# Tiles 4 to 7 of the second norm transposed by DMAs instead of by TensorE

## What was changed

Tiles 4 to 7 of the second norm go by `dtr` where they went by `tr` and `tre`. All else follows from this one condition: the steps in the orders, who frees an `xnb` buffer, and what the FFN's products wait for.

```diff
 def turned_by_dma(i):
 
     which, b, t = i
-    return which == "1" and b > 0 or which == "2" and t >= 8
+    return which == "1" and b > 0 or which == "2" and t >= 4
```

## What the kernel has to compute

```python
def rms_norm(x, g):
    y = x * lax.rsqrt(jnp.mean(x * x, axis=-1, keepdims=True) + EPS)
    return y * g

# x: (16, 2048, 1024) float32, D_FF = 2816
h = rms_norm(x, norm1_g)
# ... gated convolution, forgetting attention, cross-attention on h, merged by sigmoid gates ...
x = x + merged @ w_o
h2 = rms_norm(x, norm2_g)                 # the second norm
gu = h2 @ w_ffn_in
x = x + (silu(gu[..., :D_FF]) * gu[..., D_FF:]) @ w_ffn_out
```

## The kernel as it stood

| | before |
|---|---|
| time, median of 3 runs | 3013.87 us |
| lowest, highest | 3012.1, 3410.92 us |
| the profiled execution's own time | 3004.88 us |
| its span, slowest core (core 4) | 3003.3 us |
| spans of all cores | 2991.6 to 3003.3 us |
| TensorE busy | 2900.7 us (97%) |
| ScalarE, VectorE busy | 43%, 34% |
| share of TensorE in the chain that ended last | 93% |
| mean granted TensorE clock, by core | 0.994 to 0.999 |

### One profiled run, no edit

How to read it: one execution, slowest core, us unless ns; L and a number is a source line. 1 busy time by engine, 2 the same in 40 slices (tenths; PEclk the granted TensorE clock), 3 DMA queues, 4 the chain that set the end, 5 groups by cost and what they waited for, 6 DMA issues and landing times.

```text
span 3003.3 us, 46110 instructions; the slowest of 8 cores (2991.6 to 3003.3 us)
## 1 busy us (share of the span) xinstructions
PE 2900.7 (97%) x15878; PEld 1421.6 (47%) x16194; DVE 1026.4 (34%) x1722; ACT 1287.6 (43%) x2194; POOL 210.0 (7%) x303
## 2 busy tenths in 40 slices
PE   6999999999999999999999999989999999999999
PEld 3555555444444444444445555544444444444444
DVE  3344444223343422122113444442333434221111
ACT  5677777233461432134116777761426514310110
POOL 1220000001000000000000000000010000000000
PEclk9999999999999999999999999999999999999999
DMA  8899310346223545575661211112552216444323
GB/s 173 106 114 119 37 22 1 43 70 80 33 36 43 189 119 137 157 198 126 140 120 22 29 15 22 22 22 29 82 66 29 50 29 219 119 127 151 106 81 102
DMA packets 238287, 254.50 MB, mean 85 GB/s; under 512 B 43594, under 2 KB 191216, under 8 KB 238064
## 3 DMA queue, kind: packets, MB, share of 16 engines
q0 software_dynamic: 169648, 153.65, 32.2%
q1 hardware_dynamic: 67488, 97.54, 11.4%
q10 hardware_dynamic: 928, 0.35, 0.1%
HBM read 293.99 MB, written 50.86 MB: 115 GB/s over the span
## 4 chain that ended last, share of the span: by engine, by line
PE 93%; issue 2%; DMA 2%; ACT 2%; DVE 1%; POOL 0%; ACTq 0%; DVEq 0%; POOLq 0%
PE bank L938 75%; PE bank_tr L938 6%; PE bank L1015 4%; PE bank L998 3%; PE bank L851 3%; DMA W<-w_in 1%; PE bank L1002 1%; PE bank_tr L851 1%; ACT pb L1151 1%; DMA W<-w_fo 1%; PE bank_tr L965 1%; PE bank L1023 0%; ACT tmp L1141 0%; DVE R L1301 0%; DMA W<-w_br_conv 0%
## 5 line engine op out<-in xcount | busy, mean ns | idle before, releaser
L938 PE MATMUL bank<-R,W 128*128 128x512 bf16 x4329 | 1034.8, 380 | 25.0 <-DVE VYC L1301 7.5
L938 PEld LDWEIGHTS bank<-R,W 128*128 128x128 bf16 x4424 | 426.5, 98 | 512.9 <-issue 32.7
L1151 ACT ACTIVATE pb<-bank,bias_all,key_scale 128x512 bf16<-128x512 f32 (+3 forms) x640 | 444.6, 711 | 184.7 <-PE bank L998 101.2
L938 PE MATMUL bank<-VYC,W 128*128 128x512 bf16 (+1 forms) x1576 | 363.9, 372 | 2.0 <-DMA W<-w_br_conv 0.4
L938 PE MATMUL bank<-R,VYC 128*128 128x512 bf16 x1438 | 326.6, 379 | 1.8
L1191 ACT ACTIVATE tmp<-bank 128x512 f32<-128x512 f32 x176 | 104.9, 597 | 474.6 <-PE bank L938 474.3
L1157 ACT ACTIVATE tmp<-bank 128x512 f32<-128x512 f32 x192 | 114.5, 597 | 441.0 <-PE bank L938 440.8
L1414 DVE TENSOR_TENSOR VYC<-bank,tmp 128x512 bf16<-128x512 f32 x176 | 121.8, 692 | 474.9 <-PE bank L938 402.8
L1015 PE MATMUL bank<-VYC,pb 128*128 128x129 bf16 x2176 | 227.5, 220 | 16.6 <-ACT pb L1151 14.7
L938 PEld LDWEIGHTS bank<-VYC,W 128*128 128x128 bf16 x1600 | 157.3, 98 | 180.6 <-issue 8.0
L1015 PEld LDWEIGHTS bank<-VYC,pb 128*128 128x128 bf16 x2176 | 170.1, 98 | 146.9 <-issue 36.6
(11 more groups left out here) (138 smaller groups left out, 2559.5 us busy)
## 6 DMA issues: line engine op xcount, KB each, us to landing
W<-w_in POOLq DMA_DIRECT2D x62, 512.0 KB, 9.1
xt<-x SPq DMA_DIRECT2D x52, 512.0 KB, 6.1
Q<-out SPq DMA_DIRECT2D x64, 256.0 KB, 3.3
out<-Q SPq DMA_DIRECT2D x64, 256.0 KB, 2.6
VYC<-w_fg POOLq DMA_DIRECT2D x24, 512.0 KB, 7.3
W<-w_fu POOLq DMA_DIRECT2D x22, 512.0 KB, 6.3
VYC<-w_fu POOLq DMA_DIRECT2D x22, 512.0 KB, 4.5
W<-w_fo POOLq DMA_DIRECT2D x22, 512.0 KB, 4.5
```

Of the source, the lines that this page charges most:

```text
L938: m = nc.tensor.matmul(out, lhsT=l, rhs=r, start=(i == 0), stop=(i == len(pairs) - 1))
L1151: act(out=pbs[place[step]][:, c0:512], in_=bank[place[("qk", k)]][:, c0:512], func=AF.Exp, scale=key_scales(h, j // 4)[:, j % 4:j % 4 + 1] ...
```

## Timing with the edit

The kernel now needs 0.9% more time.

| | before | after |
|---|---|---|
| time, median | 3012.98 us (4 runs) | 3036.08 us (4 runs) |
| ratio, 95% interval | | 1.009 [1.0074, 1.0105] |
| span, slowest core | 3003.3 us | 3034.3 us |
| span, mean of the 8 cores | 2997.7 us | 3025.4 us |

The change makes the kernel slower by 0.9%, about 27 us (the two medians differ by 23 us). Ratios here and all times and traces of the experiments leave out the executions, or the dies, that ran at a lower clock than the other die.

What follows compares the result with a forecast made beforehand. The prediction took TensorE to bound the stage: four 7 us landings and three 1.9 us links put tile 7 at 1058.9, needed at 1038.8, losing 20 us per batch, 40 us for both. Forecast 3052 us, range 3026 to 3084 us.

Steps and rivals of the forecast that it cites:

- TensorE bounds the stage without a gap: During the output projection TensorE is busy without a gap, one tile per 3.90 us, and goes straight into the FFN.
- nothing gives lost time back: After the wait at the FFN's start, nothing gives TensorE time back: 20 us lost per batch, 40 us for both.
- The saving: Eight transposes per tile leave TensorE: about 0.4 us for each of 8 tiles, 3 us in all, inside the wait.
- The loop: Ahead of the FFN, two xnb buffers and SyncE's queue make tiles go strictly one after the other: 20 us per batch.
- links of about 1.9 us: Between transpositions of tiles 4 to 7: normalize, issue load, issue transposition (1.28 + 0.34 + 0.3 us), three per batch.
- The landing: Each transposition of tiles 4 to 7 lands after an estimated 7 us; four per batch, 28 us.
- The forecast for 5 us landings: Alternative case for the transpositions ahead of the FFN: if each lands in 5 us, the loss is 24 us.
- The lower clock after the idle time: After TensorE's wait at the FFN, a lower clock could add some time; no size given.

## Review

### Why the prediction was right

The measured outcome is a loss of 27 us, 0.9%, and its main cause is a closed loop. With two buffers the normalization of tile t waits until the transposition of tile t-2 has landed, and in SyncE's order that transposition is issued only behind a load that waits for the normalization of tile t-1. So four landings (a landing is the time from a transfer's issue until its data are there) of about 5 us, that could have overlapped, follow each other. In the two batches TensorE waits 20.7 us for a landing and 4.3 us for VectorE, which the loop holds up: 25.0 us. Opened at either place, with four buffers or with the transposition ahead of the load, the kernel gets back 16.2 or 14.4 us of these waits, and the loss falls from 0.9% to 0.3%.

Point by point:

- That TensorE bounds the stage without a gap, and that nothing gives lost time back: right. Waits, the lower clock and the saved transposes add up to 26.9 us; the span, as the mean of the cores, grew by 27.7 us.
- The saving, "about 0.4 us" for each of 8 tiles: 0.45 us by the trace, 3.6 us in all. It can show only when the waits are taken away: with four buffers, each transposition right behind its own tile and the loads later, the kernel took 0.9987 [0.9972, 1.0001] of the time before, which has the size of the saving but is not clear of noise.
- The loop, with links of about 1.9 us (normalize, issue a load, issue the transposition) from one landing to the next issue: right; they took 1.92 to 1.93 us. One name in it was wrong: the load that waits for the normalization of tile t-1 is that of tile t+4, not t+3. No term hangs on it.
- The landing, taken as 7 us because the DMA engines are busy at 0.93 there: too long. The four took 5.76, 4.85, 5.08 and 4.90 us, 20.6 us in place of 28. This term is 7.4 of the 7.6 us by which tile 7 came sooner than forecast (1051.28 us against 1058.9), so 14.8 us in two batches, about the size of the 16 us between the forecast of 3052 and the 3036 us measured. Part of the mistake, by the DMA share, was to price a loop as if it ran under the load of the open pipeline: while everything waits, stores and loads stop too, and the share fell from 1.02 to 0.77, at 182 in place of 303 GB/s. That is argued and not tried alone, and the first landing took only 5.76 us at the share of 1.02, with no other transposition beside it. The forecast for 5 us landings, a loss of 24 us, was the one to take; the range of 3026 to 3084 us holds, by the same sum, for landings of about 3.6 to 10.9 us.
- The lower clock after the idle time, left as something that "could add some": 2.3 us per batch on the slowest core, at 0.50 of the clock for 4.6 us; 5.5 us for both batches as the mean of the cores.
- Not in the prediction: a second limit behind the loop. With four buffers and the transposition ahead of the load TensorE still waited 7.3 and 10.1 us (two runs), because tile 7's transposition was issued late: 7.1 us behind its normalization on the core that was read, 6.2 us of which SyncE spent on issuing what stood ahead of it. With tile 7 alone given to the DMA, and so no loop at all, TensorE waited 4.5 us, again for the place in the queue: in the first batch, on six of the eight cores, the transposition stands behind a load that waits for a store, and that store takes 6.1 to 7.3 us to land.

The Trainium skill, "Advanced Engine Details and Errata", section "X-Bar Transpose (TRN2)", says that transposing DMAs are as fast as plain ones. The trace does not bear that out for one tile's landing and issue, as far as transfers at different load can be compared: the 256 KB of a tile landed 4.85 to 5.76 us after their issue, and plain transfers of 256 KB between SBUF and HBM after a median of 3.3 to 3.6 us elsewhere in the same kernel; the issue takes SyncE 1.2 to 2.1 us against 0.34 us for a load.

### What to carry to other kernels

Before work moves from an engine to a DMA, follow who frees the DMA's source buffer and what stands ahead of it in its issue queue: if both lead back to the step before, the price is the landing time once per tile, not once. More buffers or another place in the queue then matter more than the speed of the transfer, and when the first loop is open the next limit of the queue shows at once. The Trainium skill, "DMA: Bandwidth & Descriptors", section "Rules for kernel authors", advises to issue a DMA early and to wait for it late; the kernel that issued each transposition right behind its own tile bears it out: with landings of about 8 us instead of 5, its time was 0.9987 [0.9972, 1.0001] of that before.

### What the runs showed of the hardware

Transpositions that overlap with each other and with loads and stores take longer each: issues of 2.3 to 2.9 us and landings of 8.0 to 8.2 us for tiles 6 and 7 with four buffers and each transposition right behind its own tile, where the DMA share was 1.03. One at a time, in the change itself, took 2.10 us and 5.76 us at a share of 1.02, and 1.22 us and about 5 us at a share of 0.6 to 0.8. A tile's transposition moves in many small packets: the hardware queue has 8,448 packets more than before for eight more tiles, 1,056 each, all under 512 B.

The price of a short idle time was not the same each time. With tile 7 alone by DMA, TensorE's wait of 2.58 us in the first batch was followed by a clock of 0.56 over 2.3 us, and one of 3.22 us in the second by 1.00 (timeline, then stages):

```profile
1042.70 12.21 PE L939 MATMUL bank<-R,W 128*128 128x512 bf16 x48 [2.58 <-DMA R<-xnb]
...
2536.14 10.52 PE L939 MATMUL bank<-R,W 128*128 128x512 bf16 x48 [3.22 <-DMA R<-xnb]
```
```profile
1042.70:1045.00 2.30, 2.30 (x7) 0.84 (x8) 0.00 (x0) 0.00 (x0) 0.00 (x0) 0.56 0.00 0
...
2536.10:2540.00 3.90, 3.86 (x18) 1.77 (x19) 0.14 (x1) 0.60 (x1) 0.00 (x0) 1.00 0.00 0
```

In all kernels, the one before among them, some cores have a further wait of TensorE near 1300 to 1325 us, 1.8 to 9.3 us long, in the FFN's second half, while the next batch's transpositions land after up to 28 us (26 us before). It comes and goes by core and run and blurs the times of the slowest core by some microseconds. In the one trace of each kernel it is longer in most of the experiments (mean of the cores: 0.9 us before, 2.0 us in the change, 3.8 us with four buffers, 4.9 us with tile 7 alone by DMA), so not all of the 0.2 to 0.3% that these still lose is shown to lie ahead of the FFN; its cause was not tried.
